# Ending one token stream before the other at four stage changes of a two-layer hybrid block

## The edit

All on-chip memory is placed by hand (`place`) and the whole kernel is one block. At four stage changes (feed-forward to mixer in both layers, mixer to feed-forward in layer 0, and layer 0 to layer 1) the last two panels of the output product are kept split at the same time, the very last one in memory of its own (`held`): TensorE runs context on both panels and then latent on both. The pre-norm of the next stage and its first four halves (`Head`) move into the tail and run for context first and for latent second. Halves 0 and 1 have their split weights in `ext_head`, 2 and 3 in the usual buffer. One low part of a half and four of the eight context low parts of the activations go to GpSimd. `product_first_pair` and `prenorm_*` stay for the kernel's first stage and the last feed-forward. The `w_mod` chunks are divided anew (four go from one feed-forward stage to the next), the small dt product takes its weights unsplit and in four column groups, and the last layer's mixer begins with two xbc pairs. The core of the diff, without changes of indentation:

```diff
+def head_un_dve(K, dve, head, s, j, norms):
+    if j == 0:
+        dve.wait_ge(K.rb_ready[s].sem, K.rb_ready[s].at(norms))
+        dve.wait_ge(K.dve_step.sem, K.dve_step.own())
+    if s == 0 and j >= HEAD_SLOTS:
+        before, count = (K.head_ul[0], (j - 3) // 2) if j % 2 else (K.head_even, (j - 2) // 2)
+    elif s == 1 and j < HEAD_SLOTS:
+        before, count = (K.head_ul[0], (j + 5) // 2) if j % 2 else (K.head_even, (j + 6) // 2)
+    elif s == 1:
+        before, count = K.head_ul[1], j - 3
+    if s == 1 or j >= HEAD_SLOTS:
+        dve.wait_ge(before.sem, before.at(count))
+    ins = K.nc.vector.scalar_tensor_tensor(head.un[:, j % HEAD_SLOTS, :], K.res[:, j, head_cols(s)], K.gain[:, j, s:s + 1],
+                                           K.bank[6 + s][:, 0:CTX], ALU.mult, ALU.mult)
+    ins.then_inc(K.head_un[s].inc(), 1)
+def head_uh_act(K, act, head, s, j):
+    act.wait_ge(K.head_un[s].sem, K.head_un[s].at(j + 1))
+    un = head.un[:, j % HEAD_SLOTS, :]
+    ins = K.nc.scalar.activation(head.uh[:, j, head_cols(s)], un, ACT.Identity, bias=head_shift(K, head, s, j))
+    ins.then_inc(K.head_uh[s].inc(), 1)
+    if s == 0 and j % 2 == 0:
+        K.nc.scalar.activation(un, un, ACT.Identity, bias=head_shift(K, head, s, j)).then_inc(K.head_uf.inc(), 1)
+def head_ul_dve(K, dve, head, s, j):
+    cols = head_cols(s)
+    dve.wait_ge(K.head_uh[s].sem, K.head_uh[s].at(j + 1))
+    ins = K.nc.vector.scalar_tensor_tensor(head.ul[:, j, cols], head.un[:, j % HEAD_SLOTS, :], head_shift(K, head, s, j),
+                                           r32(head.uh[:, j, cols]), ALU.add, ALU.subtract)
+    ins.then_inc(K.head_ul[s].inc(), 1)
+def head_ul_pool(K, pool, head, j):
+    cols = head_cols(0)
+    pool.wait_ge(K.head_uf.sem, K.head_uf.at(j // 2 + 1))
+    ins = K.nc.gpsimd.tensor_tensor(head.ul[:, j, cols], head.un[:, j % HEAD_SLOTS, :], r32(head.uh[:, j, cols]), ALU.subtract)
+    ins.then_inc(K.head_even.inc(), 1)
+def head_pair_pe(K, pe, head, s, nth):
+    split, cols = K.ext_head, head_cols(s)
+    pe.wait_ge(K.lo_done.sem, K.lo_done.at(nth + 2))
+    behind = 3
+    for step in range(8 + behind):
+        for half, k in ((0, step), (1, step - behind)):
+            if not 0 <= k < 8:
+                continue
+            if s == 0 and k % 2 == 0:
+                pe.wait_ge(K.head_even.sem, K.head_even.at(k // 2 + 1))
+            else:
+                pe.wait_ge(K.head_ul[s].sem, K.head_ul[s].at(k + 1 if s else (k + 1) // 2))
+            h, l, bank = head.uh[:, k, cols], head.ul[:, k, cols], K.bank[half][:, cols]
+            K.nc.tensor.matmul(bank, split[:, 0, half, k, :], h, start=k == 0, stop=False)
+            K.nc.tensor.matmul(bank, split[:, 0, half, k, :], l, start=False, stop=False)
+            ins = K.nc.tensor.matmul(bank, split[:, 1, half, k, :], h, start=False, stop=k == 7)
+            if k == 7 and s == 1:
+                ins.then_inc(K.half_done.inc(), 1)
...
-        nth = self.halves + n - 2
-        for half in range(2):
-            part(half, 0, nth + half, False, True)
-        if len(self.streams) == 2:
+        nth = self.halves + 2 * self.n_panels
+        if self.held:
+            before_last, last = self.n_panels - 2, self.n_panels - 1
             def sums_after(k):
                 if k == 4:
                     self.sums_pe(pe, 0)
@@ -586,24 +718,52 @@ class OutProduct:
                 if k == 1:
                     self.factors_pe(pe, 0)
-            part(0, 1, nth, False, True, sums_after)
-            part(1, 1, nth + 1, False, True, factors_after)
+            def squares_after(k):
+                if k in (1, 2, 4, 5):
+                    self.square_sum_pe(pe, 0, (1, 2, 4, 5).index(k))
+            def latent_squares_after(k):
+                if k in (1, 3, 5):
+                    self.square_sum_pe(pe, 1, k // 2)
+            def latent_factors_after(k):
+                if k == 0:
+                    self.square_sum_pe(pe, 1, 3)
+                elif k == 4:
+                    self.factors_pe(pe, 1, 2)
+            part(before_last, 0, 0)
+            part(before_last, 1, 0)
+            if self.mods and n <= self.mods + 1:
+                mod_set_turn_pe(K, pe, self.mod_group)
+            part(last, 0, 0)
+            part(last, 1, 0)
+            part(before_last, 0, 1, sums_after)
+            part(before_last, 1, 1, factors_after)
+            part(last, 0, 1)
+            part(last, 1, 1, squares_after)
+            self.factors_pe(pe, 0, 2)
             if self.mods:
-                pe.wait_ge(K.mod_evac.sem, K.mod_evac.own())
+                pe.wait_ge(K.mod_evac.sem, K.mod_evac.at(self.mod_group + 1))
             self.sums_pe(pe, 1)
             self.factors_pe(pe, 1)
-            self.square_sums_pe(pe, 0)
-            self.factors_pe(pe, 0, 2)
-            self.square_sums_pe(pe, 1)
-            self.factors_pe(pe, 1, 2)
+            head_pair_pe(K, pe, self.head, 0, nth)
+            self.head_half(pe, 0, 2, nth, latent_squares_after)
+            self.head_half(pe, 0, 3, nth, latent_factors_after)
+            head_pair_pe(K, pe, self.head, 1, nth)
+            self.head_half(pe, 1, 2, nth)
+            self.head_half(pe, 1, 3, nth)
         else:
+            for half in range(2):
+                part(self.n_panels - 1, half, 0)
             warm_pe(K, 3, 5)
             self.sums_pe(pe, 0)
             warm_pe(K, 2, 5)
             self.factors_pe(pe, 0)
             if self.norm_follows:
...
+    def head_half(self, pe, s, half, nth, after_k=None):
+        head, cols = self.head, head_cols(s)
+        product_half(self.K, pe, self.K.bank[half][:, cols], half % 2, 8, lambda k: head.uh[:, k, :], lambda k: head.ul[:, k, :],
+                     (s * CTX, CTX), True, True, nth + half, None, after_k, ((self.K.lo_done.sem, self.K.lo_done.at(nth + 4)), None),
+                     "half" if s else None)
...
+        def spare_half(half):
+            act.wait_ge(K.half_done.sem, K.half_done.at(self.halves + 2 * self.n_panels - 5 + half))
+            head_hi_act(K, act, half)
+        def shifted(s, begin, end):
+            for j in range(begin, end):
+                head_uh_act(K, act, self.head, s, j)
+        if self.held:
+            if self.mods:
+                act.wait_ge(K.mod_evac.sem, K.mod_evac.at(self.mod_group + 1))
+            head_hi_act(K, act, 0)
+            head_hi_act(K, act, 1)
         tile(0, 0)
         tile(0, 1)
         root(0, 1)
-        if len(self.streams) == 2:
+        if self.held:
+            spare_half(2)
+            squares(0, 0, 2)
+            spare_half(3)
+            squares(0, 2, 8)
             tile(1, 0)
-            squares(0, 0, 1)
+            root(0, 2)
             tile(1, 1)
-            squares(0, 1, 3)
+            shifted(0, 0, 2)
             root(1, 1)
-            squares(0, 3, 8)
-            squares(1, 0, 1)
-            root(0, 2)
-            squares(1, 1, 2)
-            split_ahead_act(K, act, (0,))
-            squares(1, 2, 5)
-            split_ahead_act(K, act, (1,))
-            squares(1, 5, 8)
+            shifted(0, 2, 4)
+            for j in range(4):
+                shifted(0, 4 + j, 5 + j)
+                squares(1, j, j + 1)
+            squares(1, 4, 8)
             root(1, 2)
+            shifted(1, 0, 8)
...
+    def pool(self, pool):
+        K = self.K
+        def residual(i, begin, end):
+            for n in range(begin, end):
+                residual_pool(K, pool, i, *self.streams[i], n, self.tok, self.y)
+        residual(0, 0, 5)
+        if self.held:
+            nth = self.halves + 2 * self.n_panels
+            head_lo(K, pool, K.nc.gpsimd, 2, nth)
+            head_ul_pool(K, pool, self.head, 0)
+            head_ul_pool(K, pool, self.head, 2)
+            residual(1, 0, 1)
+            head_ul_pool(K, pool, self.head, 4)
+            residual(1, 1, 2)
+            head_ul_pool(K, pool, self.head, 6)
+            residual(1, 2, 5)
...
+            head_lo(K, dve, K.nc.vector, 0, nth)
+            tile_squares(0, 0)
+            head_lo(K, dve, K.nc.vector, 1, nth)
+        else:
             tile_squares(0, 0)
         tile_squares(0, 1)
         factors(0, 1)
-        if len(self.streams) == 2:
+        if self.held:
+            residual(0, 0, 8)
             tile_squares(1, 0)
-            residual(0, 0, 5)
-            tile_squares(1, 1)
-            residual(0, 5, 7)
-            factors(1, 1)
-            residual(0, 7, 8)
-            for n in range(3):
+            for n in range(4):
                 pair(0, n)
-            residual(1, 0, 2)
-            pair(0, 3)
-            residual(1, 2, 6)
+            head_lo(K, dve, K.nc.vector, 3, nth)
             factors(0, 2)
-            pair(1, 0)
-            residual(1, 6, 7)
-            pair(1, 1)
-            residual(1, 7, 8)
-            split_ahead_dve(K, dve, (0,))
-            pair(1, 2)
-            pair(1, 3)
+            tile_squares(1, 1)
+            normed(0, 0)
```

(133 more changed lines are left out.)

1956 lines of the change are left out of this document (971 added, 985 removed).

## The computation

```python
def modulate(h, g_pre, shift, scale):
    return rmsnorm(h, g_pre) * (1 + scale) + shift

def gated_residual(h, y, g_post, gate, weight):
    return h + weight * gate * rmsnorm(y, g_post)

def swiglu_half(h, m, k, g_pre, g_post, wg, wu, wd):
    u = modulate(h, g_pre, m[3 * k], m[3 * k + 1])
    y = (jax.nn.silu(u @ wg) * (u @ wu)) @ wd
    return gated_residual(h, y, g_post, m[3 * k + 2], MACARON_WEIGHT)

def reference(x, c, ctx, c_ctx, ...):      # x, ctx: (1, 256, 1024); w_gate, w_up: 1024 x 2816
    for i in range(DEPTH):                 # DEPTH = 2
        x   = swiglu_half(x, mx, 0, ...)
        ctx = swiglu_half(ctx, mc, 0, ...)
        uc = modulate(ctx, norm_pre[i, 1], mc[3], mc[4])
        # last layer: only the scan states of context; otherwise the mixer, its
        # residual and the second feed-forward of context as well
        ...
        yx, _, _ = mixer(modulate(x, norm_pre[i, 1], mx[3], mx[4]) @ w_in[i], s_f, s_b, ...)
        x = gated_residual(x, yx @ w_out[i], norm_post[i, 1], mx[5], 1.0)
        x = swiglu_half(x, mx, 2, ...)
    return x
```

## Baseline

| what | value |
| --- | --- |
| time, median of 3 (lowest to highest) | 2211.86 us (2210.92 to 2213.03) |
| the profiled execution's own time | 2211.01 us |
| its span | 2209.2 us |
| granted TensorE clock, mean | 0.975 |
| TensorE busy | 2076.2 us (94%) |
| TensorE weight load busy | 1726.4 us (78%) |
| VectorE busy | 1376.2 us (62%) |
| ScalarE busy | 849.9 us (38%) |
| GpSimd busy | 364.5 us (16%) |
| DMA | 291.02 MB, mean 132 GB/s |

### Profiler output for the unedited kernel

How to read it: one execution, slowest core, us unless ns; L and a number is a source line. 1 busy time by engine, 2 the same in 40 slices (tenths; PEclk the granted TensorE clock), 3 DMA queues, 4 the chain that set the end, 5 groups by cost and what they waited for, 6 DMA issues and landing times. The chain is left out here.

```text
span 2209.2 us, 28189 instructions
## 1 busy us (share of the span) xinstructions
PE 2076.2 (94%) x11189; PEld 1726.4 (78%) x11189; DVE 1376.2 (62%) x2117; ACT 849.9 (38%) x1452; POOL 364.5 (16%) x311
## 2 busy tenths in 40 slices
PE   6999999899889989899999989999998988898998
PEld 4888787877556768787878878888887766798998
DVE  4887884559778542878777662222626778655444
ACT  3322222445455343422222242223224535645444
POOL 0111100233112300111110011111003333401110
PEclk9999999899999989899999989999998999999999
DMA  7555553213233212355555423333432233443553
GB/s 280 202 184 189 185 195 108 79 58 107 76 93 108 77 58 96 124 192 184 183 188 192 157 86 96 96 96 96 134 105 60 77 116 120 129 134 116 190 181 124
DMA packets 251089, 291.02 MB, mean 132 GB/s; under 512 B 9342, under 2 KB 211022, under 8 KB 250958
## 3 DMA queue, kind: packets, MB, share of 16 engines
q1 hardware_dynamic: 249927, 286.95, 39.6%
q10 hardware_dynamic: 1031, 2.28, 0.3%
HBM read 288.02 MB, written 1.18 MB: 131 GB/s over the span
## 5 line engine op out<-in xcount | busy, mean ns | idle before, releaser
L93 DVE TENSOR_TENSOR split<-raw,split 128x1024 fp32r<-128x1024 f32 (+1 forms) x308 | 369.3, 1199 | 527.9 <-ACT split L85 520.6
L85 ACT ACTIVATE split<-raw 128x1024 fp32r<-128x1024 f32 (+1 forms) x292 | 302.7, 1037 | 816.3 <-PE bank L146 805.6
L144 PE MATMUL bank<-uh,split 128*128 128x512 f32 (+1 forms) x1344 | 488.8, 364 | 1.1 <-DVE split L93 1.1
L145 PE MATMUL bank<-ul,split 128*128 128x512 f32 (+1 forms) x1344 | 487.3, 363 | 0.0
L146 PE MATMUL bank<-uh,split 128*128 128x512 f32 (+1 forms) x1344 | 487.3, 363 | 0.0
L208 DVE SCALAR_TENSOR_TENSOR mod_acc<-raw_mod,cond,mod_acc 128x512 f32<-128x512 f32 x448 | 330.2, 796 | 0.0
L144 PEld LDWEIGHTS bank<-uh,split 128*128 128x128 f32 x1344 | 253.7, 189 | 49.5 <-issue 10.4
L146 PEld LDWEIGHTS bank<-uh,split 128*128 128x128 f32 x1344 | 253.7, 189 | 39.3
L145 PEld LDWEIGHTS bank<-ul,split 128*128 128x128 f32 x1344 | 253.7, 189 | 38.8
L144 PE MATMUL bank<-hh,split 128*128 128x256 f32 (+1 forms) x836 | 281.3, 336 | 1.7 <-DVE split L93 1.7
L145 PE MATMUL bank<-hl,split 128*128 128x256 f32 (+1 forms) x836 | 278.6, 333 | 0.0
(11 more groups left out here) (235 smaller groups left out, 2649.6 us busy)
## 6 DMA issues: line engine op xcount, KB each, us to landing
raw_mod<-in_w_mod SPq DMA_DIRECT2D x128, 512.0 KB, 5.3
raw<-in_ffn_w_gate SPq DMA_DIRECT2D x44, 1024.0 KB, 5.2
raw<-in_ffn_w_up SPq DMA_DIRECT2D x44, 1024.0 KB, 5.2
raw<-in_w_in SPq DMA_DIRECT2D x40, 1024.0 KB, 5.1
raw<-in_ffn_w_down SPq DMA_DIRECT2D x32, 1024.0 KB, 5.0
raw<-in_w_out SPq DMA_DIRECT2D x16, 1024.0 KB, 5.0
raw<-in_ffn_w_down SPq DMA_DIRECT2D x16, 768.0 KB, 4.5
decay<-cum_rows SPq DMA_DIRECT2D x48, 256.0 KB, 3.9
```

The costliest lines, as they stand in the source:

```text
L85: ins = K.nc.scalar.activation(K.wh[:, half, 0:kn, :], K.raw[:, slot, 0:kn, half * P:half * P + P], ACT.Copy)
L93: ins = K.nc.vector.tensor_tensor(K.wl[:, half, 0:kn, :], K.raw[:, slot, 0:kn, half * P:half * P + P], r32(K.wh[:, half, 0:kn, :]), ALU.su ...
L144: K.nc.tensor.matmul(bank[:, 0:tn], K.wh[:, half, k, :], h, start=first and k == 0, stop=False)
L145: K.nc.tensor.matmul(bank[:, 0:tn], K.wh[:, half, k, :], l, start=False, stop=False)
```

## Expected

TensorE was taken to bound the kernel nearly everywhere except at stage changes. Gains of 39 + 17 + 4 = 60 us, taken as 53 after some is given back, gave 2159 us, 8 in 10 between 2138 and 2187.

## Timing with the edit

New time over old: 0.9892, so faster.

The changed kernel takes 2189.78 us, median of 4 runs (2186.27 to 2191.46), against 2211.94 us before (2210.92 to 2213.03): a ratio of 0.9892, 95% interval 0.988 to 0.9904. It is 22 us faster (1.1%); 53 us were forecast. The profiled execution took 2186.27 us, its span is 2184.6 us. It was the fastest of the four, so the spans of the two traces lie 24.6 us apart where the medians lie 22.2 apart.

What follows compares the result with a forecast made beforehand.

Steps and rivals of the forecast that it cites:

- The sum's step that failed: At the stage changes: gains counted from the end of the last latent matmul, four halves ending 31 us after it.
- The second step that was short: Behind the last latent matmul: VectorE's work, latent's norm and its halves 2 and 3 end 31 us after it, before 44.
- Context's part: Behind the last latent matmul: about 1 us before context's scaling, then 9 us of scaling and low parts with latent's residual.
- The term that was too small: Before latent's norm: some 6 us for the squares, pair sums and second root, so it starts near 17 us.
- the three changes put at 13 us: First three stage changes: four halves end 31 us after the last latent matmul instead of 44, 13 us won at each.
- The fourth change: Last of the four stage changes: the pair before was latent alone, the four halves now are xbc, needed whole; 17 us.
- The dt product: In two mixers: 24 matmuls of 512 columns become 16 in column groups, about 2 us saved in each.
- VectorE's chains and small gaps: In the mixers: their own VectorE chains and small gaps give some back, so 53 us is taken instead of 60.
- The way to the other side: In the tail: per-tile waits keep the clock at half, 23 us of product take 46; kernel 2220 us; slower 0.05.

## Review

### Why the prediction got the direction and missed the size

The forecast was 2159 us, a gain of 53 us; measured were 2189.78 us against 2211.94, a gain of 22 us (ratio 0.9892, interval 0.988 to 0.9904), outside the forecast range of 2138 to 2187 us. The gain came from context's products under latent's norm chain. It fell short mainly because latent's last product, from whose end the forecast counted, itself ended 4 to 6 us later than the spacing of its matmuls gives, and because the chain behind it was some 3 us longer than forecast.

- That products put under the norm chains would bring the gain was right, and it is the main cause of it. With the changed kernel's TensorE order altered in one place, so that context's four halves run after latent's second root and not under the chain that leads to it, the kernel took 2218.33 us: 28.5 us more than the changed kernel and 0.23% more than the kernel before. In that order the rest of the change (single block, memory placed by hand, dt product, altered tail) came to a loss of 5 us in sum. What each part of it is worth by itself was not measured, except for the dt product.
- The sum's step that failed is the start of its count: T, the end of latent's last product, was taken as where it was, with 13 us won from there at each of three changes and 17 at the fourth. T itself moved. The 96 latent matmuls of the two kept panels took 18.1 us at the first change where their spacing gives 11.5. The change had put context's four square sums inside latent's last half, and in TensorE's queue the matmuls behind a sum wait for it: TensorE stood 1.52 us before the first one, the granted clock fell to half 1.7 us after it had resumed, and the rest of the half ran at 1.2 GHz. The last latent product ended at 425.8 us instead of 419.95.
- What made TensorE stand so long was one VectorE add of 256 columns from SBUF, 1.39 us long instead of 0.42, held up by GpSimd's low part of half 2 that the change had moved there. With this low part on VectorE alone the add took 0.42 us, the stop 0.55 us, the clock stayed full until T, T came 3 us earlier at the first change, and the kernel took 2176.25 us. Filling the gap with 12 unread matmuls left the add at 1.42 us, kept the clock full until T, moved T by 2 us and gave 2178.15 us. Taking the square sums out of the half, with the add left long, gave 2176.48 us. These are three ways to 11.6 to 13.5 us; they share one loss and do not add up. At three of the changes the four halves ended 2.2 to 4 us earlier by them, at the second, where the clock had stayed full until T, 0 to 1.3 us.
- The add and the clock are about half of T's delay. With the add short and the clock full the 96 matmuls still took 15.1 us; with the square sums behind them they took 12.6. The other 2.5 us are the price of having the sums inside the half, and most of it came back behind T when they were moved there: with either edit the halves ended 49.1 to 49.5 us after the first latent product.
- The second step that was short is the chain behind T. It was put at 31 us to the end of the fourth half and took 34.5. Context's part was sized well: its scaling started 0.9 us after T (1 was forecast) and VectorE had its last operand ready 9.6 us later (9 was forecast). The term that was too small is the stretch from there to latent's scaling (squares, pair sums, second root), put at some 6 us, 7 in the sum, and measured at 9.1. So latent's scaling started 19.6 us after T and not 17. Part of this is that latent's four square sums and the factors stand at fixed steps between context's products: the last pair sum was done at 439.9 us, the root only at 443.45, the factors at 444.78. With the sums and factors at earlier steps (and the low part on VectorE) latent's scaling started 18.1 us after T, the halves ended 32.9 us after it, and the kernel took 2170.66 us. Of the 3.5 us that were missing, these runs explain 1.5; the rest was not taken apart. Even this kernel is 12 us slower than the 2159 forecast.
- Of the three changes put at 13 us, the first won 5.1 us, the second about 8 and the third about 4.5, read from the lead of ScalarE's evacuations. The second won most, and it is the one where the clock stayed full until T.
- The fourth change was put at 17 us. Its tail is like the others (T at 18.7 us, halves end at 53.2 after the first latent product), and with its dt product the lead over the kernel before rose from 21.4 to 29.8 us there. That the xbc tiles were computed earlier did not carry 17 us through: the mixer behind it and the last feed-forward gave back 5 us of the 29.8, where the forecast took off 7 us for VectorE's chains and small gaps in all. Why they gave back just that much was not tried.
- The dt product was put at 2 us for each mixer. It took 3.6 us of TensorE instead of 5.7 in both, and the lead rose by 1.7 us over the first, so this term held.
- The way to the other side, a half clock that stays through the tail, was half seen: the clock did fall, from 421.3 to 434.9 us at the first change, but it began before T, over latent's last half. At the second change it fell only behind T, and there the halves ended 50.5 us after the first latent product instead of 52.4 to 53.2.

In sum for the first change: forecast 13 us, of which 5.9 went to the later T and 3.3 to the longer chain behind it (the fifth half, the first product behind the four, starts 34.3 us after T), while the kernel before took 45.3 us from T to its fifth half and not 44, which gives 1.3 back; the fifth half starts 5.1 us earlier.

### What to carry to other kernels

When small steps of a side chain (a sum, a broadcast) are laid between the matmuls of a main product, each is a wait in TensorE's queue: count it at the time the side chain can be ready, on its slowest engine, and put it behind the product or where it is surely ready. Before work is moved to GpSimd, look which VectorE operations with two SBUF operands run beside it; here a GpSimd operation of 2.4 us, at four places, cost the kernel 13.5 us, the half clock that came with it included. And a sum that counts from an event must ask whether the change moves the event.

### What the runs showed of the hardware that was not expected

- A gap of 1.52 us in TensorE's work, followed by a half with sums between its matmuls, was followed by 13.6 us of half clock (421.3 to 434.9 us). With 12 matmuls in the gap and nothing else changed, the clock was full until T, the end of latent's last product, and the mean granted clock of the execution was 0.983 instead of 0.975. The same gap at the second change did not bring the clock down before T (it fell 2.3 us behind it); what decides between the two was not tried.
- VectorE's add of 128 x 256 with both operands in SBUF took 1.39 to 1.42 us while a 128 x 1024 GpSimd subtraction ran, and 0.42 us without it. Its low parts of the activations, of the same size and also from SBUF, took 0.79 and 1.04 us where they ran beside GpSimd's operations of 0.73 and 0.74 us, and 0.47 to 0.49 us in the other ten. VectorE's operations of the same size with one operand in PSUM took 0.42 us beside GpSimd's adds (413 to 416 us).
- The dt product with unsplit weights in four column groups of 32 took 3.6 us for 16 matmuls of 512 columns, recorded as 32 that last 0.59 us each and overlap: four start within 0.03 us of each other, and the next four some 0.43 us later. The 24 single ones before were 0.23 us apart and took 5.7 us.
